# First part of a layer's head: rows scaled ahead of the transposes, and small products packed into column and row groups

## Chip, cores and metric

One core of a Trainium2 chip runs the whole kernel. The metric is the device time of one execution in microseconds (us), median of several runs; less is better.

## What is computed

One layer over 256 latent tokens and 256 context tokens of width 1024. The part that the change touches is the beginning: RMS norm with adaptive scale and shift, the combined input projection, and the forget gates, which come out of a low-rank product.

```python
def rms_norm(x, w):
    y = x32 * lax.rsqrt(jnp.mean(x32 * x32, axis=-1, keepdims=True) + EPS)
    return (y * w).astype(x.dtype)

mod     = silu(c)     @ w_ada + b_ada          # shift, scale, gate, twice
mod_ctx = silu(c_ctx) @ w_ada + b_ada
hn_ctx  = rms_norm(ctx, norm1_w) * (1 + csc1) + csh1
hn      = rms_norm(x,   norm1_w) * (1 + sc1)  + sh1
p = hn @ w_in                                  # q, k, v, r, low-rank gates, conv
z = (z_low @ up + bias)                        # z_low has rank 16 per direction
log_a = log_sigmoid(z) / 16
# then: chunked gated linear attention | gated short convolution -> w_out -> residual
# then: RMS norm -> top-4-of-32 mixture of experts (clamped SwiGLU) -> residual -> RMS norm
```

All arithmetic is fp32, except for the gather of tokens into experts.

## The kernel before

Each engine has its own program; semaphores order them. Weights come as tiles of 128 x 8 x 512 (2 MB) into six slots of a ring, which SyncE fills in the order of HEAD_LOADS (lines 51 to 58). A tile's load waits for the job, or for the partial sum, that used its slot before. The first tiles are ada2, ada0 (scale and shift, first half), the q/k tile, ada3, ada1 (second half), then v. TensorE's results go through eight PSUM banks. `plan_jobs` gives every piece of TensorE's work a bank; a job waits until the bank's previous job was read.

The head runs so. ScalarE loads c, c_ctx and two bias vectors as rows and makes a sigmoid (569). It squares the rows of x and then of the context with a running sum (576) and takes the root (579). VectorE makes silu (756), copies the transposed columns (760, 761), takes the reciprocal of the root (765) and multiplies the identity by it (770), which gives a diagonal matrix for each of four groups of 128 tokens: groups 0 and 1 are x, 2 and 3 the context. TensorE transposes the small rows (job cT, 1234), and multiplies each block of 128 x 128 tokens by its diagonal (1252), which transposes and scales in one product (jobs xT00 to xT31, banks 2 to 5 in turn). VectorE copies the x banks to hnT (775), ScalarE those of the context.

Then `conditioning(a)` (1262) multiplies the two conditioning columns by an ada tile, in four column groups of 32, `modulation(half)` (1273) turns the result into columns, and VectorE (783 to 798) and ScalarE (597) apply it to hnT, four of the eight blocks k per half. `low_rank(half)` (1286) multiplies hnT by the 32 gate columns w_aa: each k goes to its own column group with all 512 tokens, so the four partial sums lie below one another in one bank, are copied to aT (601, 128 x 512), and are added when `z` (1329) contracts over all 128 rows with up_blk, in which the gate weights stand four times. Between them stand the q/k products `qk(g, half)` (1301), which need 4 blocks k each. After z come the value products (1226), and the partial sums of the later ada tiles, which VectorE forms (830, 833) and TensorE adds up over rows (1244).

An instruction of TensorE in fp32 stands in the trace as two passes, two records; a transpose as one.

Of the kernel before, what the change touches and what calls it, by code (L numbers as in the profile page):

```python
# [81 lines left out]
def plan_jobs():  # L82
# [4 lines left out]
    def job(name, banks):  # L87
        n = turn.get(banks, 0)
        turn[banks] = n + 1
        add_job(name, banks[n % len(banks)])  # L90

    job("cT", (7,))
    for g in range(4):
        for half in range(2):
            job(f"xT{g}{half}", (2, 3, 4, 5))
# [9 lines left out]
    for g in range(4):  # L105
        job(f"z{g}", (7, 2))
    job("v0", (4, 5, 6))
# [55 lines left out]
def hybrid_layer(nc, x, c, ctx_tok, c_ctx, w_ada, b_ada, norm1_w, w_in, a_up_f, a_bias_f, a_up_b, a_bias_b,  # L163
# [3 lines left out]
    with ExitStack() as stack:  # L167
# [38 lines left out]
        def there(name, kb, shape, dt=F32):  # L206
            return at(name, shape, dt, offset=loop_at + int(kb * KB))
# [32 lines left out]
        table = there("table", 60, [1, ICOLS + 1 + E], I32)  # L240
        aT = there("aT", 62, [P, 2 * SEQ])
        keep = there("keep", 62, [P, HEADS, 2, CH])
# [7 lines left out]
        ada_sb = there("ada_sb", 68, [P, 2, 2, P])  # L250
        diag = there("diag", 70, [P, 4, P])
        q_dec = there("q_dec", 68, [P, 4, SEQ])
# [67 lines left out]
        def sem(name):  # L320
            return stack.enter_context(nc.semaphore(name))

        def sems(name, n):
# [18 lines left out]
        mod_step, mod_ready = sem("mod_step"), sem("mod_cols")  # L342
        sq_done, rs_sqrt, rs_done, diag_done = (
            sem(n) for n in ("squares", "roots", "rstd_ready", "diag_ready"))
        hn_x, hn_c = sem("hn_x_ready"), sem("hn_ctx_ready")
# [45 lines left out]
        def filled(ins, name):  # L391
            ins.then_inc(full[JOBS[name][0]], 1)
# [167 lines left out]
        def _(act):  # L560
# [6 lines left out]
            act.dma_start(rows0[64:72, :], norm1_w[0].rearrange("(k p) -> k p", p=P)).then_inc(l_rows, 16)  # L567
            act.wait_ge(l_rows, 64)
            act.activation(c_sig[:, :], rows0[0:2 * KC, :], ACT.Sigmoid).then_inc(c_sigd, 1)

            act.wait_ge(pool_step, at_step["cols"])
            for pair, (tokens, arrived) in enumerate(((h1, l_x), (ctx_rows, l_ctx))):
                act.wait_ge(arrived, 32)
                for t in range(2):
                    m = 2 * pair + t
                    act.activation(sq_out[:, :], tokens[:, t, :], ACT.Square,
                                   accum_out=sums[:, m:m + 1]).then_inc(sq_done, 1)
                    act.wait_ge(sq_done, m + 1)
                act.activation(rstd[:, 2 * pair:2 * pair + 2], sums[:, 2 * pair:2 * pair + 2], ACT.Sqrt,
                               bias=eps_col[:, 0:1], scale=1.0 / D).then_inc(rs_sqrt, 1)  # L580

            for g in (2, 3):
# [17 lines left out]
            act.wait_ge(aa_rest, 3)  # L600
            was_read(copy(aT[:, :], ps[:, :]), "aa")
            for g in range(4):
# [149 lines left out]
        def _(dve):  # L752

            dve.memset(c_st[:, :, :], 0.0).then_inc(c_zero, 1)
            dve.wait_ge(c_sigd, 1)
            dve.tensor_tensor(rows0[0:2 * KC, :], rows0[0:2 * KC, :], c_sig[:, :], ALU.mult).then_inc(c_silud, 1)
            ps = await_job(dve, "cT")
            dve.wait_ge(c_zero, 1)
            for s in range(2):
                dve.tensor_copy(c_st[:, :, s:s + 1], ps[:, s * KC:(s + 1) * KC].unsqueeze(2)).then_inc(c_ready, 1)  # L760
            was_read(dve.tensor_copy(cols0[:, :], ps[:, 0:72]), "cT")

            for pair in range(2):
                dve.wait_ge(rs_sqrt, pair + 1)
                dve.reciprocal(rstd[:, 2 * pair:2 * pair + 2], rstd[:, 2 * pair:2 * pair + 2]).then_inc(rs_done, 1)
                dve.wait_ge(rs_done, pair + 1)
                if pair == 0:
                    dve.wait_ge(pool_step, at_step["ident"])
                for g in (2 * pair, 2 * pair + 1):
                    dve.tensor_scalar(diag[:, g, :], ident[:, :], rstd[:, g:g + 1], None, ALU.mult)\  # L770
                        .then_inc(diag_done, 1)
            for g in (0, 1):
                for half in range(2):
                    ps = await_job(dve, f"xT{g}{half}")
                    was_read(dve.tensor_copy(hnT[:, 0, 4 * half:4 * half + 4, g * P:(g + 1) * P],
                                             ps[:, :].rearrange("p (k t) -> p k t", k=4)), f"xT{g}{half}")
            dve.wait_ge(c_ready, 2)
# [441 lines left out]
        def _(pe):  # L1219
# [9 lines left out]

            pe.wait_ge(pool_step, at_step["ident"])  # L1230
            pe.wait_ge(c_silud, 1)
            pe.wait_ge(l_rows, 64)
            ps = await_bank(pe, "cT")
            filled(pe.transpose(ps[:, 0:72], rows0[:, :], ident[0:72, 0:72]), "cT")

            partial = {4: g1_bc[:, 0:NT], 5: g1_bc[:, NT:2 * NT], 6: mod[:, 1, 0:NT], 7: mod[:, 1, NT:2 * NT],
                       8: mod[:, 0, 0:NT], 9: mod[:, 0, NT:2 * NT], 10: g2h[:, :], 11: scaled[:, :]}

            def ada_sum(a):
# [4 lines left out]
                filled(pe.matmul(ps[:, :], ones[:, :], partial[a], start=True, stop=True), f"ada{a}")  # L1244

            for g in range(4):
                pe.wait_ge(diag_done, g + 1)
                for half in range(2):
                    ps = await_bank(pe, f"xT{g}{half}")
                    for k in range(4):  # L1250
                        cols = slice((4 * half + k) * P, (4 * half + k + 1) * P)
                        ins = pe.matmul(ps[:, k * P:(k + 1) * P], (h1, ctx_rows)[g // 2][:, g % 2, cols], diag[:, g, :],  # L1252
                                        start=True, stop=True)
                    filled(ins, f"xT{g}{half}")
# [23 lines left out]
            def low_rank(half):  # L1278
                if half == 0:
                    pe.wait_ge(l_aa, 16)  # L1280
                    await_bank(pe, "aa")
                for k in range(4 * half, 4 * half + 4):
                    pe.wait_ge(hn_x, k + 1)
                    pe.wait_ge(hn_c, k + 1)
                    q = k % 4
                    ins = pe.matmul(aa_ps[32 * q:32 * q + 32, :], w_aa[:, k, :], hnT[:, :, k, :],
                                    start=(half == 0), stop=(half == 1), skip_group_check=True)
                    if 4 <= k < 7:
                        ins.then_inc(aa_rest, 1)
                if half:  # L1290
                    filled(ins, "aa")
# [26 lines left out]
            qk(2, 0)  # L1318
            qk(3, 0)
            conditioning(1)  # L1320
            modulation(1)
            low_rank(1)
            for g in range(4):
                qk(g, 1)
            after_read(pe, "aa")
            pe.wait_ge(l_up, 128)
            for g in range(4):
                ps = await_bank(pe, f"z{g}")
                filled(pe.matmul(ps[:, :], aT[:, g * P:(g + 1) * P], up_blk[:, :], start=True, stop=True), f"z{g}")
            tile_landed(v_tile)  # L1330
# [377 lines left out]
```

## Time and profile before

| | us |
|---|---|
| median of 3 runs (1190.02 to 1191.06) | 1190.75 |
| the profiled execution, whole | 1188.78 |
| its span, first to last instruction | 1187.0 |
| TensorE busy in it | 1098.6 |
| VectorE / ScalarE / GpSimd busy | 313.2 / 159.1 / 31.4 |

The profile shows one execution. Its chain is the work that ended last, followed back from the end: each piece was released by the one before. A landing is the time from the start of a DMA's issue until its data are there. TensorE's clock as granted has two levels, 1.2 GHz (0.5) and 2.4 GHz (1.00).

### The profile page before, as it was taken

The numbers are of one execution on the slowest core, as the hardware profiler recorded it, in microseconds if no ns is written. First come the engines' busy times: TensorE is split into PE (matmuls) and PEld (weight loads), VectorE is DVE, ScalarE is ACT, GpSimd is POOL, SyncE is SP. The second block draws the span as 40 slices with busy tenths as digits, with TensorE's granted clock in tenths as the row PEclk, the third lists the DMA queues.
The fourth block names the chain that finished last, engine by engine and source line by source line (L and its number), as shares of the span: only waits on it lengthen the run. The fifth ranks groups of instructions, "written<-read, shape, count | busy, mean of one in ns | idle before, by whom it ended". The sixth has DMA issues, their size and how long they took to land.

```text
span 1187.0 us, 17618 instructions
## 1 busy us (share of the span) xinstructions
PE 1098.6 (93%) x6785; PEld 505.0 (43%) x6786; DVE 313.2 (26%) x768; ACT 159.1 (13%) x345; POOL 31.4 (3%) x69
## 2 busy tenths in 40 slices
PE   5999999899999999999999999999999999999996
PEld 4545884543343344333333343444333333333332
DVE  2287554621111112111111122111211111111113
ACT  4132101300000001100111011000000000000002
POOL 2310001100000000000000000000000000000000
PEclk9999999899999999999999999999999999999999
DMA  9999381379999999999999969999999999999995
GB/s 352 361 371 363 117 318 31 148 324 427 430 427 430 427 430 427 430 427 430 427 430 427 430 239 415 431 427 430 427 430 427 430 427 430 427 430 427 430 427 209
DMA packets 51363, 452.34 MB, mean 381 GB/s; under 512 B 4072, under 2 KB 4288, under 8 KB 26736
## 3 DMA queue, kind: packets, MB, share of 16 engines
q1 hardware_dynamic: 49600, 447.76, 90.5%
q0 software_dynamic: 1632, 4.28, 1.2%
q8 instruction: 13, 0.21, 0.1%
q10 hardware_dynamic: 112, 0.04, 0.0%
q14 instruction: 6, 0.05, 0.0%
HBM read 451.01 MB, written 1.05 MB: 381 GB/s over the span
## 4 chain that ended last, share of the span: by engine, by line
PE 59%; DMA 33%; DVE 5%; issue 1%; ACT 1%; DVEq 0%; ACTq 0%; SPq 0%
DMA ring_gu<-in_w_gu_dram 32%; PE bank L1591 26%; PE bank L1617 11%; PE bank L1400 4%; PE bank L1226 3%; PE bank L1576 3%; PE bank L1457 2%; DVE gu_b L1161 2%; PE bank L1301 2%; PE bank L1606 1%; DVE gu_c L1168 1%; PE bank L1252 1%; DVE act_st L1178 1%; PE bank L1262 1%; PE bank L1647 1%
## 5 line engine op out<-in xcount | busy, mean ns | idle before, releaser
L1591 PE MATMUL bank<-ring_gu,xs 128*64 128x512 f32 x2112 | 479.6, 598 | 18.8 <-DMA ring_gu<-in_w_gu_dram 18.2
L1591 PEld LDWEIGHTS bank<-ring_gu,xs 128*64 128x64 f32 x2112 | 148.0, 137 | 310.9 <-issue 256.3
L1617 PE MATMUL bank<-ring_dn,act_st 128*64 128x512 f32 x1056 | 233.9, 595 | 40.5 <-DVE act_st L1178 40.5
L1617 PEld LDWEIGHTS bank<-ring_dn,act_st 128*64 128x64 f32 x1056 | 87.4, 137 | 161.9 <-issue 161.9
L1145 DVE TENSOR_SCALAR pick<-slot_no,item_pos 128x128 bf16<-128x128 f32 x66 | 18.7, 284 | 413.6 <-PE bank L1647 413.6
L562 ACT ACTIVATE put<-bank 128x256 f32<-128x256 f32 x33 | 12.7, 383 | 682.7 <-PE bank L1647 682.7
L1153 DVE SCALAR_TENSOR_TENSOR y_tok<-bank,slot_w,g2h 128x512 f32<-128x512 f32 x33 | 24.8, 750 | 213.9 <-PE bank L1617 213.9
L1161 DVE TENSOR_TENSOR gu_b<-bank,bias_e 128x512 f32<-128x512 f32 x66 | 45.4, 688 | 119.3 <-PE bank L1606 119.3
L1576 PE MATMUL bank<-y_tok,put 64*128 64x512 f32 x264 | 65.6, 615 | 0.9 <-DVE y_tok L1153 0.9
L1567 PE MATMUL bank<-pick,hn_parts 128*128 128x64 bf16 x1632 | 53.2, 193 | 0.8 <-DVE pick L1100 0.8
L1567 PEld LDWEIGHTS bank<-pick,hn_parts 128*128 128x128 bf16 x1632 | 52.6, 98 | 1.3 <-DVE pick L1100 0.9
L562 ACT ACTIVATE gu_rows<-bank 128x512 f32<-128x512 f32 x66 | 39.4, 597 | 97.0 <-PE bank L1591 97.0
L1606 PEld LDWEIGHTS bank<-ident,gu_rows 128*128 128x128 f32 x264 | 37.0, 210 | 34.5 <-issue 26.8
L1606 PE MATMUL bank<-ident,gu_rows 128*128 128x128 f32 x264 | 49.5, 310 | 1.4
L1400 PE MATMUL bank<-hnT,ring 128*128 128x256 f32 x192 | 42.8, 381 | 0.2 <-DVE states L913 0.2
L1226 PE MATMUL bank<-ring,hnT 128*128 128x512 f32 x96 | 41.9, 592 | 0.0
L1576 PEld LDWEIGHTS bank<-y_tok,put 64*128 64x128 f32 x264 | 22.8, 186 | 43.2 <-issue 43.2
L1400 PEld LDWEIGHTS bank<-hnT,ring 128*128 128x128 f32 x192 | 36.1, 190 | 6.6 <-issue 2.0
L714 ACT ACTIVATE sig<-gu_c 128x256 f32<-128x256 f32 x66 | 27.2, 413 | 39.5 <-DVE gu_c L1166 39.5
L1178 DVE SCALAR_TENSOR_TENSOR act_st<-gu_c,gated 128x256 f32<-128x256 f32 x66 | 28.0, 425 | 2.2
L1457 PE MATMUL bank<-ring,yT 128*128 128x512 f32 x64 | 28.0, 596 | 0.2 <-ACT yT L562 0.2
L1226 PEld LDWEIGHTS bank<-ring,hnT 128*128 128x128 f32 x96 | 18.3, 190 | 22.9 <-issue 22.9
(277 smaller groups left out, 592.9 us busy)
## 6 DMA issues: line engine op xcount, KB each, us to landing
ring_gu<-in_w_gu_dram SPq DMA_DIRECT2D x128, 2048.0 KB, 22.3
ring_dn<-in_w_dn_dram SPq DMA_DIRECT2D x64, 2048.0 KB, 21.3
ring<-in_w_ada_dram SPq DMA_DIRECT2D x12, 2048.0 KB, 20.6
ring<-in_w_in_dram SPq DMA_DIRECT2D x6, 2048.0 KB, 17.4
ring<-in_w_out_dram SPq DMA_DIRECT2D x2, 2048.0 KB, 12.1
ada_bias<-in_b_ada_dram POOLq DMA_DIRECT2D x8, 256.0 KB, 6.1
h<-in_x_dram SPq DMA_DIRECT2D x2, 512.0 KB, 3.8
ctx_rows<-in_ctx_dram SPq DMA_DIRECT2D x2, 512.0 KB, 7.1
```

The lines of the kernel that those rows point to most:

```text
L562: return act.activation(o, i, ACT.Copy)
L714: act.activation(sig[:, n], gu_c[:, n, 0:2, :], ACT.Sigmoid, scale=ALPHA).then_inc(sig_done, 1)
L1161: dve.tensor_tensor(b.rearrange("p q (h t) -> p (q h) t", h=2), flip_ps[n][:, :].rearrange("p (f t) -> p f t", f=8), bias_e[:, 8 * n:8 * n ...
L1178: dve.scalar_tensor_tensor(out=act_st[:, 4 * n:4 * n + 4, :].rearrange("p (f h) t -> p f (h t)", f=2), in0=gu_c[:, n, 2:4, :], scalar=1.0, ...
L1226: ins = pe.matmul(ps, lhs(k), ring[:, head_slot(t), k, cols], start=(k == 0), stop=(k == KC - 1))
L1400: ins = pe.matmul(ps[:, f * SEQ:(f + 1) * SEQ], ring[:, head_slot(t), k, (2 * half + f) * P:(2 * half + f + 1) * P], hnT[:, 0, k, :], star ...
L1457: ins = pe.matmul(ps[:, :], yT[:, k, t * P:(t + 1) * P], ring[:, head_slot(t_out), k, :], start=(k == 4), stop=(k == 3))
L1567: ins = pe.matmul(gather_ps[:, k * TOK:(k + 1) * TOK], hn2_parts[:, t, part, k // 2 * 2 * P + k % 2:(k // 2 + 1) * 2 * P:2], pick[:, t, 0: ...
L1576: ins = pe.matmul(acc[2 * t + h][:, :], put[rows, t * P:(t + 1) * P], y_tok[rows, :], start=False, stop=last, skip_group_check=True)
L1591: ins = pe.matmul(gu_ps[n][h * TOK:(h + 1) * TOK, :], xs[:, GU_K * j + c, :], cols.rearrange("p (a b) -> p a b", b=8)[:, :, 4 * h:4 * h + ...
L1606: ins = pe.transpose(flip_ps[n][:, q * P:(q + 1) * P], gu_rows[:, n, low:low + NT - 3:4], ident[:, :])
L1617: ins = pe.matmul(dn_ps[h * TOK:(h + 1) * TOK, :], act_st[:, DN_K * n + c % 2 * 2 + c // 2, :], ring_dn[:, n, c, h * NT:(h + 1) * NT], sta ...
```

## The change

ScalarE takes one root ahead of everything (its result is not used), then squares and roots for x and the context, and makes the sigmoid only after those. VectorE scales the rows by the reciprocal instead of the identity: x into a new buffer x_scaled, the context in place. TensorE transposes the scaled rows with the plain identity. The transpose of the small rows, cT, stands between groups 1 and 2, and VectorE makes silu after all scaling and copies cT after the four x banks. `low_rank` gives each token group a column group and sums over all eight k in it, so aT is 128 x 128 with the 32 gate columns of token group g in rows 32g to 32g + 31. `z` becomes 16 products of 32 rows by 128 columns, in four row groups, which go to four banks (7, 2, 0, 1). `qk(3, 0)` stands after `modulation(1)`.

```diff
--- before.py
+++ after.py
@@ -89,8 +89,9 @@
         turn[banks] = n + 1
         add_job(name, banks[n % len(banks)])
 
-    job("cT", (7,))
     for g in range(4):
+        if g == 2:
+            job("cT", (7,))
         for half in range(2):
             job(f"xT{g}{half}", (2, 3, 4, 5))
     job("adaP2", (0,))
@@ -103,7 +104,7 @@
     job("adaP1", (1,))
     job("modT1", (7,))
     for g in range(4):
-        job(f"z{g}", (7, 2))
+        job(f"z{g}", ((7, 2, 0, 1)[g],))
     job("v0", (4, 5, 6))
     job("ada4", (1, 0))
     job("v1", (4, 5, 6))
@@ -238,7 +239,7 @@
         up_to = there("up_to", 58, [P, 2, P])
         beyond = there("beyond", 59, [P, 2, P])
         table = there("table", 60, [1, ICOLS + 1 + E], I32)
-        aT = there("aT", 62, [P, 2 * SEQ])
+        aT = there("aT", 62, [P, P])
         keep = there("keep", 62, [P, HEADS, 2, CH])
         up_blk = there("up_blk", 64, [P, 2 * QK])
         scaled = there("scaled", 64, [P, NT])
@@ -248,7 +249,7 @@
         ident_bf = there("ident_bf", 67.5, [P, P], BF16)
         la = there("la", 68, [P, 4, 2 * QK])
         ada_sb = there("ada_sb", 68, [P, 2, 2, P])
-        diag = there("diag", 70, [P, 4, P])
+        x_scaled = there("x_scaled", 16, [P, 2, D])
         q_dec = there("q_dec", 68, [P, 4, SEQ])
         k_inv = there("k_inv", 72, [P, 4, SEQ])
         resid = there("resid", 68, [P, 2, D])
@@ -340,8 +341,8 @@
         ada_part = sem("ada_partial")
         ada_rest, aa_rest = sem("ada_col_groups"), sem("aa_col_groups")
         mod_step, mod_ready = sem("mod_step"), sem("mod_cols")
-        sq_done, rs_sqrt, rs_done, diag_done = (
-            sem(n) for n in ("squares", "roots", "rstd_ready", "diag_ready"))
+        sq_done, rs_sqrt, rs_done, rows_scaled = (
+            sem(n) for n in ("squares", "roots", "rstd_ready", "rows_scaled"))
         hn_x, hn_c = sem("hn_x_ready"), sem("hn_ctx_ready")
         z_step, e_step, ln_step, la_ready = (sem(n) for n in ("z_step", "exp_step", "ln_step", "la_ready"))
         k_ready, bx, qd_ready = sem("k_end_ready"), sem("b_exp"), sem("qk_decayed")
@@ -565,10 +566,8 @@
             act.dma_start(rows0[KC:2 * KC, :], c_ctx.rearrange("(k p) -> k p", p=P)).then_inc(l_rows, 16)
             act.dma_start(rows0[16:64, :], b_ada[0].rearrange("(k p) -> k p", p=P)).then_inc(l_rows, 16)
             act.dma_start(rows0[64:72, :], norm1_w[0].rearrange("(k p) -> k p", p=P)).then_inc(l_rows, 16)
-            act.wait_ge(l_rows, 64)
-            act.activation(c_sig[:, :], rows0[0:2 * KC, :], ACT.Sigmoid).then_inc(c_sigd, 1)
-
             act.wait_ge(pool_step, at_step["cols"])
+            act.activation(rstd[:, 4:5], eps_col[:, 0:1], ACT.Sqrt)
             for pair, (tokens, arrived) in enumerate(((h1, l_x), (ctx_rows, l_ctx))):
                 act.wait_ge(arrived, 32)
                 for t in range(2):
@@ -578,6 +577,8 @@
                     act.wait_ge(sq_done, m + 1)
                 act.activation(rstd[:, 2 * pair:2 * pair + 2], sums[:, 2 * pair:2 * pair + 2], ACT.Sqrt,
                                bias=eps_col[:, 0:1], scale=1.0 / D).then_inc(rs_sqrt, 1)
+            act.wait_ge(l_rows, 64)
+            act.activation(c_sig[:, :], rows0[0:2 * KC, :], ACT.Sigmoid).then_inc(c_sigd, 1)
 
             for g in (2, 3):
                 for half in range(2):
@@ -598,7 +599,7 @@
                                    scale=scale_c[:, k, 1:2]).then_inc(hn_c, 1)
             ps = await_job(act, "aa")
             act.wait_ge(aa_rest, 3)
-            was_read(copy(aT[:, :], ps[:, :]), "aa")
+            was_read(copy(aT[:, :], ps[:, 0:P]), "aa")
             for g in range(4):
                 ps = await_job(act, f"qk{g}")
                 if g < 2:
@@ -752,28 +753,27 @@
         def _(dve):
 
             dve.memset(c_st[:, :, :], 0.0).then_inc(c_zero, 1)
+            for pair in range(2):
+                dve.wait_ge(rs_sqrt, pair + 1)
+                dve.reciprocal(rstd[:, 2 * pair:2 * pair + 2], rstd[:, 2 * pair:2 * pair + 2]).then_inc(rs_done, 1)
+                dve.wait_ge(rs_done, pair + 1)
+                src, out_rows = ((h1, x_scaled), (ctx_rows, ctx_rows))[pair]
+                for t in range(2):
+                    m = 2 * pair + t
+                    dve.tensor_scalar(out_rows[:, t, :], src[:, t, :], rstd[:, m:m + 1], None, ALU.mult)\
+                        .then_inc(rows_scaled, 1)
             dve.wait_ge(c_sigd, 1)
             dve.tensor_tensor(rows0[0:2 * KC, :], rows0[0:2 * KC, :], c_sig[:, :], ALU.mult).then_inc(c_silud, 1)
+            for g in (0, 1):
+                for half in range(2):
+                    ps = await_job(dve, f"xT{g}{half}")
+                    was_read(dve.tensor_copy(hnT[:, 0, 4 * half:4 * half + 4, g * P:(g + 1) * P],
+                                             ps[:, :].rearrange("p (k t) -> p k t", k=4)), f"xT{g}{half}")
             ps = await_job(dve, "cT")
             dve.wait_ge(c_zero, 1)
             for s in range(2):
                 dve.tensor_copy(c_st[:, :, s:s + 1], ps[:, s * KC:(s + 1) * KC].unsqueeze(2)).then_inc(c_ready, 1)
             was_read(dve.tensor_copy(cols0[:, :], ps[:, 0:72]), "cT")
-
-            for pair in range(2):
-                dve.wait_ge(rs_sqrt, pair + 1)
-                dve.reciprocal(rstd[:, 2 * pair:2 * pair + 2], rstd[:, 2 * pair:2 * pair + 2]).then_inc(rs_done, 1)
-                dve.wait_ge(rs_done, pair + 1)
-                if pair == 0:
-                    dve.wait_ge(pool_step, at_step["ident"])
-                for g in (2 * pair, 2 * pair + 1):
-                    dve.tensor_scalar(diag[:, g, :], ident[:, :], rstd[:, g:g + 1], None, ALU.mult)\
-                        .then_inc(diag_done, 1)
-            for g in (0, 1):
-                for half in range(2):
-                    ps = await_job(dve, f"xT{g}{half}")
-                    was_read(dve.tensor_copy(hnT[:, 0, 4 * half:4 * half + 4, g * P:(g + 1) * P],
-                                             ps[:, :].rearrange("p (k t) -> p k t", k=4)), f"xT{g}{half}")
             dve.wait_ge(c_ready, 2)
             after_read(dve, "cT")
             for half in range(2):
@@ -1227,12 +1227,6 @@
                 return ins
 
 
-            pe.wait_ge(pool_step, at_step["ident"])
-            pe.wait_ge(c_silud, 1)
-            pe.wait_ge(l_rows, 64)
-            ps = await_bank(pe, "cT")
-            filled(pe.transpose(ps[:, 0:72], rows0[:, :], ident[0:72, 0:72]), "cT")
-
             partial = {4: g1_bc[:, 0:NT], 5: g1_bc[:, NT:2 * NT], 6: mod[:, 1, 0:NT], 7: mod[:, 1, NT:2 * NT],
                        8: mod[:, 0, 0:NT], 9: mod[:, 0, NT:2 * NT], 10: g2h[:, :], 11: scaled[:, :]}
 
@@ -1243,14 +1237,19 @@
                 ps = await_bank(pe, f"ada{a}")
                 filled(pe.matmul(ps[:, :], ones[:, :], partial[a], start=True, stop=True), f"ada{a}")
 
+            pe.wait_ge(pool_step, at_step["ident"])
             for g in range(4):
-                pe.wait_ge(diag_done, g + 1)
+                if g == 2:
+                    pe.wait_ge(c_silud, 1)
+                    pe.wait_ge(l_rows, 64)
+                    ps = await_bank(pe, "cT")
+                    filled(pe.transpose(ps[:, 0:72], rows0[:, :], ident[0:72, 0:72]), "cT")
+                pe.wait_ge(rows_scaled, g + 1)
                 for half in range(2):
                     ps = await_bank(pe, f"xT{g}{half}")
                     for k in range(4):
                         cols = slice((4 * half + k) * P, (4 * half + k + 1) * P)
-                        ins = pe.matmul(ps[:, k * P:(k + 1) * P], (h1, ctx_rows)[g // 2][:, g % 2, cols], diag[:, g, :],
-                                        start=True, stop=True)
+                        ins = pe.transpose(ps[:, k * P:(k + 1) * P], (x_scaled, ctx_rows)[g // 2][:, g % 2, cols], ident[:, :])
                     filled(ins, f"xT{g}{half}")
             pe.wait_ge(c_ready, 2)
             def conditioning(a):
@@ -1282,11 +1281,11 @@
                 for k in range(4 * half, 4 * half + 4):
                     pe.wait_ge(hn_x, k + 1)
                     pe.wait_ge(hn_c, k + 1)
-                    q = k % 4
-                    ins = pe.matmul(aa_ps[32 * q:32 * q + 32, :], w_aa[:, k, :], hnT[:, :, k, :],
-                                    start=(half == 0), stop=(half == 1), skip_group_check=True)
-                    if 4 <= k < 7:
-                        ins.then_inc(aa_rest, 1)
+                    for g in range(4):
+                        ins = pe.matmul(aa_ps[32 * g:32 * g + 32, 0:P], w_aa[:, k, :], tok(g)(k),
+                                        start=(k == 0), stop=(k == KC - 1), skip_group_check=True)
+                        if k == KC - 1 and g < 3:
+                            ins.then_inc(aa_rest, 1)
                 if half:
                     filled(ins, "aa")
 
@@ -1316,17 +1315,23 @@
             qk(1, 0)
             conditioning(3)
             qk(2, 0)
-            qk(3, 0)
             conditioning(1)
             modulation(1)
+            qk(3, 0)
             low_rank(1)
             for g in range(4):
                 qk(g, 1)
             after_read(pe, "aa")
             pe.wait_ge(l_up, 128)
-            for g in range(4):
-                ps = await_bank(pe, f"z{g}")
-                filled(pe.matmul(ps[:, :], aT[:, g * P:(g + 1) * P], up_blk[:, :], start=True, stop=True), f"z{g}")
+            z_ps = [await_bank(pe, f"z{g}") for g in range(4)]
+            for n in range(4):
+                cols = slice(n * P, (n + 1) * P)
+                for g in range(4):
+                    rows = slice(32 * g, 32 * g + 32)
+                    ins = pe.matmul(z_ps[g][:, cols], aT[rows, :], up_blk[rows, cols], start=True, stop=True,
+                                    skip_group_check=True)
+                    if n == 3:
+                        filled(ins, f"z{g}")
             tile_landed(v_tile)
             values(0)
             ada_sum(4)
```

## Rows read from the trace of the kernel before

**Rows 1.** Chain of waits, the expert loop near its end: start us, us, what.
```profile
1136.73 25.46 DMA ring_gu<-in_w_gu_dram
```
**Rows 2.** Timeline of SyncE: start us, us, engine, line, operation.
```profile
243.03 12.04 SPq L418 DMA_DIRECT2D ring_gu<-in_w_gu_dram  x4
```
**Rows 3.** Chain of waits, the head.
```profile
7.44 1.14 ACT sq_out L576 x2
...
9.77 1.28 ACT L579
11.93 9.76 PE bank L1252 x64
21.69 3.75 PE bank L1262 x128
...
39.02 3.65 PE bank L1301 x16
42.67 2.00 PE bank L1262 x64
46.70 2.49 PE bank L1286 x8
...
59.71 3.70 PE bank L1329 x8
63.41 6.87 PE bank L1226 x16
```
**Rows 4.** Groups by shape, VectorE, 0:130: busy us, mean ns, idle before.
```profile
L775 DVE COPY hnT<-bank 128x512 f32<-128x512 f32 x4 | 2.8, 690 | 1.6 <-PE bank L1252 1.6
...
L830 DVE TENSOR_SCALAR g_bc<-ring,c_st 128x512 f32<-128x512 f32 x2 | 1.0, 485 | 2.0 <-DMA ring<-in_w_ada_dram 2.0
L770 DVE TENSOR_SCALAR diag<-ident,rstd 128x128 f32<-128x128 f32 x4 | 1.0, 285 | 0.1
```
**Rows 5.** Timeline of SyncE, its first issues.
```profile
0.79 0.87 SPq L423 DMA_DIRECT2D h<-in_x_dram  x2
1.71 0.90 SPq L425 DMA_DIRECT2D ctx_rows<-in_ctx_dram  x2
...
11.56 9.13 SPq L438 DMA_DIRECT2D ring<-in_w_ada_dram  x2
```
**Rows 6.** DMA issues in 1.5:2, 2.5:3 and 17:18: count, KB each, us to landing.
```profile
h<-in_x_dram SPq DMA_DIRECT2D x1, 512.0 KB, 4.2
...
ctx_rows<-in_ctx_dram SPq DMA_DIRECT2D x1, 512.0 KB, 7.7
...
ring<-in_w_ada_dram SPq DMA_DIRECT2D x1, 2048.0 KB, 21.6
```
**Rows 7.** Chain of waits, 97 to 125.
```profile
97.24 1.68 PE bank L1350 x16
...
117.12 0.87 PE bank L1369 x8
...
124.91 0.61 PE bank L1382 x16
```
**Rows 8.** Windows, TensorE's products alone: stretch, us, busy (records), clock, DMA share, GB/s.
```profile
11.93:17.00 5.07, 5.07 (x24) 1.00 1.05 392
17.20:21.60 4.40, 4.40 (x41) 1.00 1.05 387
```
**Rows 9.** Timeline around the second modulation, ScalarE's row.
```profile
45.96 2.07 ACT L597 ACTIVATE hnT<-hnT,shift_c,scale_c 128x256 f32<-128x256 f32 x4 [0.97 <-DVE scale_c L791]
```
**Rows 10.** Windows: stretch, us, busy (records) of PE, PEld, DVE, ACT, POOL, clock, DMA share, GB/s.
```profile
214.00:216.00 2.00, 2.00 (x5) 0.95 (x5) 1.96 (x3) 1.40 (x2) 0.93 (x1) 0.72 1.01 434
```
**Rows 11.** Timeline of TensorE, ahead of that stretch.
```profile
210.21 1.94 PE L1493 MATMUL bank<-r_w,h2T 128*128 128x32 f32 x16 [0.34 <-ACT h2T L562]
```
**Rows 12.** Groups by shape, TensorE, 0:30.
```profile
L1273 PE MATMUL bank<-ident,ada_sb 128*128 128x128 f32 x2 | 0.7, 330 | 0.2 <-ACT ada_sb L562 0.2
```

## Prediction

> **What bounds the kernel now.** I read the chain of waits from its end backwards first, then the queue of SyncE, then the head of the chain, and the queues beside it. At the end the chain is a repetition of waits of 25.46 us for weights, each followed by a few products [rows 1]: the expert weights set the pace, and how long they take has nothing to do with the head. Their steady stream starts when SyncE, having waited for the item table, issues expert 1's tiles at 243.03 [rows 2]. So a head that is X us shorter starts that stream X us earlier and ends the kernel X us earlier; nothing later gives it back, as long as the path to the table moves as a whole. In the head the chain is TensorE almost without a break from 11.93 on [rows 3]: the reader sees one line of code follow the next, and each stop is a wait on ScalarE or VectorE of a microsecond or two. The head is therefore a question of what TensorE does and of what stands in front of its first product.
>
> **Part 1, the start.** Before, ScalarE waits for the small rows, makes the sigmoid, squares the two x tiles from 7.44 to 9.77 (2.33 us), loads the root's table (1.28 us) and takes the root; from the root's start at 11.05 (9.77 + 1.28) the reciprocal, the scaled diagonal and the hand-over to the first product at 11.93 take 0.88 us [rows 3], of which the diagonal is 0.285 [rows 4]. After, the table is loaded while x is still arriving. Both x loads are issued in 0.87 us from 0.79 [rows 5], so the second at about 1.2, and it lands 4.2 us later [rows 6]: 5.4. Squares end at 7.75, the root starts at once, and the row scaling starts some 0.55 us later (0.88 less the diagonal and a little hand-over), at 8.3. A scaling of 128x1024 isn't in the trace. At 128 columns such an operation takes 0.285, at 512 0.485 [rows 4]; on that line 1024 takes 0.75, and twice the 512 (0.97) is the other end; I take 0.75, since the line is drawn through two rows of the same operation from the same memory. The x rows are ready at 9.05 and 9.8.
>
> The context decides what follows. Its second load, issued about 2.15, lands 7.7 us later [rows 5, 6]: 9.9. Two squares, 12.2; root and 0.55, 12.75; two scalings, 14.25 (14.7 at the high price). ScalarE then loads the sigmoid's table (1.28 again) and is done by about 14.1, so VectorE, which runs in order, does silu at 14.3 to 14.55. The change thus puts silu, and the transpose cT that TensorE now has between the second and third token group, behind the context's root. Behind silu VectorE copies the four x banks, 0.69 each [rows 4]: 15.3, 16.0, 16.7, 17.4; each releases the bank that a context group waits for, then come the cT copies, which are done before TensorE asks for them at about 18. A transpose of 128x128 costs 0.109 (8 in 0.87 [rows 7]) against 0.21 for the full product (two passes of 0.107 [rows 8]), but here that hardly counts: TensorE follows the bank copies. At the full clock the last group ends at 17.95, at half of it (four transposes in 0.9 us) at 18.95. Conditioning began at 21.69 [rows 3], so it starts 2.7 to 3.7 us earlier.
>
> **The clock** takes part of that back. From 11.93 to 17.0 the records show 24 passes in 5.07 us, 0.211 each; from 17.2 to 21.6 41 in 4.40, 0.107 each [rows 8]. That is 1.2 GHz and then 2.4 GHz, after 5.2 us of products without a break (the granted clock reads 1.00 in both, so here the pace tells). Before, conditioning ran at 2.4 GHz and took 3.75 [rows 3]; after, TensorE has done only transposes, with a hole between 12.6 and 14.7, when conditioning starts. If the clock rises 5.2 us after conditioning starts at 18.95, then 5.2 us do 2.6 us of its work, 1.15 remain, and it ends at 25.3 instead of 25.44: 0.1 gained. If it has risen at 18.95, it ends at 22.7: 2.7 gained. I take the middle of the part that the next step lets through (0.1 to 1.65), 0.9, since some work at 1.2 GHz has gone before.
>
> **A cap.** The tile ada1 is the second of two issues that start at 11.56 and end at 20.7 [rows 5]; its issue begins about 16.9 and it lands 21.6 later [rows 6], at 38.5. Conditioning(1) uses it at 42.67, and the change also moves qk(3,0), 1.82 us (half of the 3.65 at 39.02), behind it [rows 3]: 40.85. So no more than 2.35 us of parts 1 and 2 arrive there, that is 1.7 of part 1.
>
> **Part 2, low-rank products.** Before, four products of 512 columns follow ScalarE's modulation of hnT, 0.52 us apart (2.07 for four [rows 9]), and the last takes 0.9 after its start; 2.49 in the second half as in the first [rows 3]. After, each k has four products of 128 columns in four column groups. That is conditioning's shape, in which 128 passes take 3.75 [rows 3], so a k with its 8 passes costs 0.23. The pace stays ScalarE's, but the tail is 0.23 instead of 0.9: 0.65 saved. The second half's tail is counted below.
>
> **Part 3, qk(3,0) behind modulation(1).** Before, from conditioning(1) at 42.67 to the end of low-rank(1) at 49.19 is 6.52, and qk(3,0) adds 1.82 ahead of it: 8.34 [rows 3]. After, qk(3,0) fills the time in which VectorE and ScalarE make and apply the modulation. It costs nothing as long as that time covers it: TensorE leaves modulation(1) at 45.4 by the old times, would finish qk(3,0) at 47.2, and ScalarE is applying from 45.96 to 48.03 [rows 9]. The end is then 48.03 plus a tail of 0.35, 5.75 after the start: 2.5 saved, with the 0.65 of the tail in it.
>
> **Part 4, gate products.** Before, four products of 128 rows by 512 columns: 3.70 us [rows 3], two of them behind bank reads. After, 16 products of 32 rows by 128 columns in four row groups and four banks, 32 passes. If the groups overlap fully, 32 passes of 0.107 over 4 are 0.9; if the weight loads of 128 columns go one by one, 0.105 each (16 passes of two columns, hence all load, in 1.68 [rows 7]), it is 3.4. The nearest row is chunk_sums, quarters of the array with 64-column loads: 16 passes in 0.61 [rows 7], 0.038 each, less than the 0.053 that half a load would cost, so loads in different groups do overlap. I take 1.4, saving 2.3, bounds 0.3 to 2.8. The Trainium skill (TensorE: Matmul & The Clock Gate, Part 3) has 3.07 times the speed for four row groups at 512 columns; an estimate by it is 3.70 / 3.07 = 1.2 us, and the sum below would be 6.55 instead of 6.35. VectorE reads z only after its first partial sum, which is tied to a tile's landing and so doesn't move with TensorE: z may now wait for it. That wait isn't on the path: the bank that z3 holds is needed again only after values(0), 6.87 us later [rows 3]; without that cover each 1 us late costs 1 us. The smaller aT copy lies beside qk and is worth nothing. The loads of the gate weights and all tile issues depend on jobs that come earlier now, so none is late.
>
> **Sum:** 0.9 + 0.65 + 2.5 + 2.3 = 6.35 us. The profiled execution took 1188.78 (span 1187.0), which becomes 1182.4; it lies 2.0 below the median of 1190.75, which becomes 1184.4. About 0.2% (2.4 us) is what a measurement of this kernel can tell from no change.
>
> **Rivals.**
> Weights one by one: row groups share the load path, part 4 saves only 0.3. For it: a load of 128 columns is as long as its product. Against it: chunk_sums. 1186.4. Chance 0.20.
> Arrivals: the clock is up early, TensorE waits for ada1, 1.7 from part 1 and 2.7 from part 4: gain 7.55, 1183.2. Chance 0.15.
> The clock stays down: transposes don't bring it up, conditioning is all at 1.2 GHz (18.95 + 7.5 = 26.45, 1.0 lost), and qk behind the sparse low-rank products is slow for its first 5.2 us (2.6 lost): 6.35 - 1.9 - 2.6 = 1.85, 1188.9, no change that can be told. For it: the clock fell in 214 to 216 (mean 0.72 [rows 10]), though the engine had no gap there; what had run before were products of 32 columns [rows 11] and transposes. Against: conditioning itself is dense. Chance 0.09. The Trainium skill (TensorE: Matmul & The Clock Gate, Part 4) says that the full clock does not engage for transposes; by that, this rival's first half holds. The row doesn't separate transposes from the small products.
> Slower: small products neither overlap nor hide their loads, each z pass paying like a lone transpose, 0.33 [rows 12]. 32 of them are 10.6 instead of 3.7, 6.9 lost, and the sum is 0.9 + 0.65 + 2.5 - 6.9 = -2.85: 1193.6. It decides from (3.7 + 4.05) / 32 = 0.24 us a pass; chunk_sums stands at 0.038. Chance 0.05.
> Not carried on: the clock also falls where routing is done [rows 10], and a shifted head may put a stretch at 1.2 GHz under denser products, taking back some 3 us: 1187.4. Chance 0.06.
>
> **How the numbers follow.** Forecast 0.45. The range goes from full overlap with the cap reached and a little luck of the clock (gain 8.7) to weights one by one with the clock late (2.4): 1182.0 to 1188.4. Faster is the forecast, weights, arrivals and not carried on (0.45 + 0.20 + 0.15 + 0.06) and 0.01 of the cold case: 0.87; same is the rest of the cold case, 0.08; slower 0.05.
>
> **What would show it.** After, ScalarE's first table load should be the root's, the first transpose start near 9.1, conditioning between 18 and 19, its 128 passes take 3.75 (clock up) to 7.5 (clock down), qk(0,0) start near 28.5. Conditioning(1) to the end of low-rank(1) should be near 5.75, the z products near 1.4, and SyncE's first issue for expert 1 near 236.7. If that issue moves and the end does not, my carrying step is wrong; if it moves by 2 or less, look at the pace of conditioning and of z.

## The result, and the profile after

The changed kernel takes 1187.35 us against 1190.05 for the kernel before, both medians of 20 runs; the ratio is 0.9979 (95% interval 0.9972 to 0.9986). It is faster by 2.5 us by the ratio (2.7 between the medians), not by 6.35; the time lies inside the stated range. The profiled execution has a span of 1184.4, 2.6 below the one before.

The chain of waits of the changed kernel, in the head (start us, us, what; compare [rows 3] and [rows 7]):

```profile
18.86 4.78 PE bank L1261 x128
...
27.67 8.76 PE bank L1300 x16
36.43 1.88 PE bank L1261 x64
...
40.24 2.00 PE bank L1261 x64
...
46.17 10.52 PE bank L1300 x32
56.69 1.10 PE bank L1331 x32
57.80 7.06 PE bank L1226 x16
...
87.18 0.87 PE bank L1238 x2
...
94.83 18.17 DMA ring<-in_w_ada_dram
...
121.73 0.66 PE bank L1387 x8
122.38 7.10 PE bank L1405 x32
```

Three places of this chain in the kernel before, which are not among the rows above:

```profile
30.07 7.06 PE bank L1301 x16
37.13 1.89 PE bank L1262 x64
...
92.59 0.86 PE bank L1244 x2
...
125.52 7.10 PE bank L1400 x32
```

Set side by side, these starts give the gain as it stands at each place: 1.80 us when conditioning ends (25.44 to 23.64), 2.40 when qk starts (30.07 to 27.67), 0.70 when qk(0,0) and qk(1,0) are done (37.13 to 36.43), 3.02 behind the second low-rank half (49.19 to 46.17), 5.61 behind z (63.41 to 57.80), 5.41 at the third column sum (92.59 to 87.18), and 3.14 behind the first chunk sums (125.52 to 122.38). SyncE's issue for expert 1 moves from 243.03 [rows 2] to 240.39, 2.64, and that is what the end shows:

```profile
240.39 12.03 SPq L419 DMA_DIRECT2D ring_gu<-in_w_gu_dram  x4
```

From this issue to the end both kernels take 944.0 us. Over the twelve profiles of this document it is 943.2 to 946.4, so the issue sets the end only to within some 3 us. The head's own steps earned 7.3 us by the end of z, a little more than the sum of 6.35, and most of it was lost in two places: 1.7 in qk, and 2.3 at the first chunk sums.

What happens at the second place stands in the waits of VectorE and of TensorE between 60 and 125 (who waited for whom: us in total, times, longest). First the kernel before, then the changed one:

```profile
DVE g2h L830 <- DMA ring<-in_w_ada_dram: 2.8, 1, 2.8
```

```profile
DVE g2h L830 <- DMA ring<-in_w_ada_dram: 7.7, 1, 7.7
...
PE bank L1387 <- DVE k_inv L884: 1.6, 2, 0.9
```

VectorE waits 7.7 us for a tile, ada10, instead of 2.8. Its partial sum for that tile starts at 113.03 (113.52 before), although everything else on VectorE is 5 us earlier. Behind the partial sum, in VectorE's order, stands the scaling of q and k (880, 884); the two banks it reads are those that the first chunk sums (1387) need. The timeline of the changed kernel:

```profile
113.03 0.49 DVE L830 TENSOR_SCALAR g2h<-ring,c_st 128x512 f32<-128x512 f32 x1 [7.73 <-DMA ring<-in_w_ada_dram]
113.55 5.47 DVE L833 SCALAR_TENSOR_TENSOR g2h<-ring,c_st,g2h 128x512 f32<-128x512 f32 x7
118.94 0.42 DVE L880 SCALAR_TENSOR_TENSOR q_dec<-bank,q_dec 128x256 f32<-128x256 f32 x1
...
120.40 0.66 PE L1387 MATMUL bank<-v_rows,k_end 64*64 64x128 f32 x8 [0.91 <-DVE k_inv L884]
```

How far this wait was from the path before stands in one line of the kernel before: the last scaling ends at 122.2, and TensorE's chunk sums start at 124.91 [rows 7], 2.7 us later.

```profile
121.76 0.42 DVE L884 TENSOR_TENSOR k_inv<-bank,k_inv 128x256 f32<-128x256 f32 x1
```

The tile was issued at 94.83 instead of 100.24 and landed only half a microsecond earlier, because the queue ahead of it is full. In the eight profiles that keep this order of loads and in which VectorE stands for the tile, it was issued at 92.5 to 100.2, and its partial sum starts at 112.6 to 114.7: at 113.4 behind the earliest issue (e5 below) and at 113.5 behind the latest (before). The windows of the changed kernel (stretch, us, busy of TensorE's products, clock, DMA share, GB/s) leave no hole in it:

```profile
90.00:95.00 5.00, 5.00 (x38) 1.00 1.05 393
95.00:100.00 5.00, 5.00 (x16) 1.00 1.05 386
100.00:105.00 5.00, 5.00 (x13) 1.00 1.04 397
105.00:110.00 5.00, 5.00 (x13) 1.00 1.05 387
```

The first place is the clock. Windows of the changed kernel around qk(0,0), in the same columns:

```profile
26.00:28.00 2.00, 1.80 (x33) 0.94 1.05 386
28.00:30.00 2.00, 2.00 (x3) 0.50 1.05 385
30.00:32.00 2.00, 2.00 (x5) 0.71 1.08 393
```

It falls to 1.2 GHz just as qk(0,0) starts, behind the new low-rank products, and is back at about 31; eight products take 8.76 instead of 7.06.

### The profile page after: what moved, and what is told of

The parts are those of the page before. It is cut to its first block, busy times and chain, and to the rows that moved or that the text cites. A ratio compares the mean times of both kernels' runs of the same rounds, so it can differ in the third digit from the quotient of the medians.

```text
span 1184.4 us, 17700 instructions
## 1 busy us (share of the span) xinstructions
PE 1096.0 (93%) x6825; PEld 504.1 (43%) x6826; DVE 314.7 (27%) x768; ACT 159.3 (13%) x346; POOL 31.5 (3%) x69
## 4 chain that ended last, share of the span: by engine, by line
PE 56%; DMA 34%; DVE 7%; issue 1%; ACT 1%; DVEq 0%; SPq 0%; ACTq 0%
DMA ring_gu<-in_w_gu_dram 32%; PE bank L1596 26%; PE bank L1622 11%; PE bank L1405 3%; PE bank L1581 3%; PE bank L1462 2%; PE bank L1226 2%; DVE gu_b L1161 2%; PE bank L1300 2%; DMA ring<-in_w_ada_dram 2%; PE bank L1611 1%; DVE gu_c L1168 1%; PE bank L1261 1%; DVE act_st L1178 1%; DMA ctx_rows<-in_ctx_dram 1%
```

## The experiments

Two theories were tried, which can both hold. **Arrival**: the weight stream sets when ada10 lands, and VectorE's order passes this on to TensorE; the rivals are the amount of VectorE's work, or that TensorE's own path counts throughout. **Clock**: the sparser low-rank products let the clock fall in qk; the rival is that this hangs on the start, or on chance. Ratios are to the kernel before, with 95% intervals.

**VectorE's scaling ahead of the partial sum**, in the changed kernel:

```diff
             ada_scale(8, mod[:, 0, 0:NT], slice(0, NT))
             ada_partial(9)
-            ada_partial(10)
             for t in range(2):
                 ps = await_job(dve, f"qkT{t}")
...
+            ada_partial(10)
             after_read(dve, "dec")
```

> The changed kernel, with VectorE's q and k scaling (the two qkT jobs) moved ahead of its partial sum for tile ada10. Theory arrival: in the changed kernel the weight stream brings ada10 at 113.0 whatever TensorE has saved, and the scaling behind it holds the banks that the first chunk sums need; TensorE then stands 2.2 us. With the order turned TensorE goes through: 2.2 us faster than the changed kernel, about 4.8 us faster than before (ratio 0.996). Rival, VectorE's amount of work: it has the same work to do before the state steps, so the chunk sums are held as long and the time stays at the changed kernel's (ratio 0.998).

Measured 0.9954 (0.9938 to 0.9970). The chain has no wait at the chunk sums any more:

```profile
112.39 6.91 PE bank L1406 x32
119.30 0.61 PE bank L1388 x16
119.91 7.10 PE bank L1406 x32
```

119.91 instead of 122.38 in the changed kernel. The work of VectorE is the same; only its order is not. The rival falls.

**The same move in the kernel before:**

> The kernel before, with the same move of VectorE's scaling ahead of the partial sum for ada10. Theory arrival: before the change TensorE came to the chunk sums at 124.9, some 2.7 us after the scaling was done, so nothing waits there and the time is that of the kernel before (ratio 0.999 to 1.001). Rival, VectorE's order is worth something by itself: the same gain of about 2 us as in the changed kernel (ratio 0.998).

Measured 0.9998 (0.9989 to 1.0007). The order is worth nothing until TensorE comes early enough to run into it. That is why the chain of the kernel before didn't show it.

**The tile earlier, VectorE's order as it is:**

```diff
-              ... ("in", X0, 3, "x1"), ("in", B0, 5, "b1"),
-              ("ada", NT * 10, 0, KC * 7), ("ada", NT * 11, 1, KC * 8), ...
+              ... ("in", X0, 3, "x1"),
+              ("ada", NT * 10, 0, KC * 7), ("in", B0, 5, "b1"), ("ada", NT * 11, 1, KC * 8), ...
```

> The changed kernel, VectorE's order as it is, but tile ada10 is loaded ahead of the tile for b instead of behind it. Theory arrival: ada10 lands one tile, some 5.4 us, earlier, at about 107.6; VectorE has its partial sum and the scaling done by about 116.5, before TensorE comes to the chunk sums at 119.3, and the time is that of e1 (ratio 0.9955). Rival, VectorE's position in its own queue and not the landing: the time stays at the changed kernel's (0.998).

Measured 0.9944 (0.9932 to 0.9956). VectorE's wait ends at 108.73:

```profile
108.73 0.49 DVE L830 TENSOR_SCALAR g2h<-ring,c_st 128x512 f32<-128x512 f32 x1 [4.09 <-DMA ring<-in_w_ada_dram]
```

One tile earlier in the queue is 4.3 us earlier at its end, and the loss at the chunk sums is gone without touching VectorE. It takes both the late tile and the order to lose the time; removing either is enough.

**A delay of 1.72 us in the head:**

```diff
             pe.wait_ge(l_up, 128)
...
+            await_bank(pe, "v0")
+            for _ in range(2):
+                pe.matmul(bank[4][:, :], ident[:, :], h1[:, 0, 0:NT], start=True, stop=True)
             tile_landed(v_tile)
             values(0)
```

> The changed kernel with two products of 512 columns, 1.72 us, put in front of the value products; nobody reads them. Theory arrival: TensorE waits 2.2 us for the scaling at 120 anyway, so the delay is swallowed there: within 0.3 us of the changed kernel (ratio 0.998). Rival, the path is TensorE's work throughout: 1.7 us slower than the changed kernel (ratio 0.9995).

Measured 0.9970 (0.9958 to 0.9982), not slower than the changed kernel; the rival's 0.9995 lies outside the interval. In the profiled execution the clock happened not to fall in qk, so TensorE came to the value products at 57.83 even with the delay (57.80 in the changed kernel without), and left the chunk sums at 122.42 (122.38). This agrees with arrival, and alone it wouldn't show it.

**Fillers on TensorE, with the scaling ahead:**

```diff
                         if k == KC - 1 and g < 3:
                             ins.then_inc(aa_rest, 1)
+                    if k < 3:
+                        filler(1, P)
...
+            def filler(n, cols):
+                for _ in range(n):
+                    pe.matmul(bank[6][:, 0:cols], ident[:, :], h1[:, 0, 0:cols], start=True, stop=True)
...
             modulation(0)
+            filler(1, NT)
```

> The kernel of e1 with filler products on TensorE whose results nobody reads: one of 512 columns behind modulation(0), where TensorE stands 1.4 us, and one of 128 columns behind each of the first three blocks of low_rank(0), where it stands 0.07 to 0.3 us between blocks. Theory clock: the sparser low-rank products let the clock fall at 27.9 and cost 1.7 us in qk; with the fillers it stays at 2.4 GHz, qk(0,0) and qk(1,0) take 7.06 instead of 8.76, and the kernel is 1.7 us faster than e1 (ratio 0.9945). Rival: the fall has nothing to do with these few microseconds (it is bound to the start, which ran at 1.2 GHz until about 21): qk still takes 8.8, and the fillers cost 0 to 0.5 us.

Measured 0.9937 (0.9924 to 0.9949), median 1181.5; the kernel of e1 has 1184.5. This is the lowest ratio here, but its interval overlaps that of e1, so what the fillers do is read from the rows. They stretch the low-rank half to 2.75 us (24.74 to 27.49) instead of 1.9, and qk(1,0) still ends 1.69 earlier, at 34.55 instead of 36.24. The timeline's rows of qk(0,0) and qk(1,0), first with the fillers, then e1:

```profile
27.42 7.13 PE L1303 MATMUL bank<-ring,hnT 128*128 128x512 f32 x16
```

```profile
26.76 9.48 PE L1301 MATMUL bank<-ring,hnT 128*128 128x512 f32 x16 [0.38 <-DMA ring<-in_w_in_dram]
```

The chunk sums are left 1.68 earlier (118.23 against 119.91), as expected; of what else the two profiles differ by, the router's products for the second tile make 1.25 (1.94 instead of 3.19), far from any filler. Nor does this run alone answer the rival, the start: in its execution the clock was already up when conditioning began, at 18.18, before any filler had run. The warm start below answers it better.

**Fillers alone**, in the changed kernel:

> The changed kernel with the fillers of e3 and without the move of VectorE's scaling. Theory arrival: what the steadier clock saves in the head runs into the same wait for ada10, so it is within 0.5 us of the changed kernel up to there (ratio 0.9975 to 0.998). Rival, the fillers alone make e3 faster than e1 and the wait doesn't matter: 2 to 3 us faster than the changed kernel (0.9955).

Measured 0.9998 (0.9988 to 1.0008). The fillers save nothing while ada10 holds the chunk sums, as expected; but the kernel is slower than the changed one, which neither theory said. The head is 2.28 us earlier at z than in the changed kernel (54.41 against 56.69), so TensorE stands 3.5 us in one piece at the chunk sums, and the clock falls there. Waits, chain and windows:

```profile
PE bank L1394 <- DVE k_inv L884: 3.7, 2, 3.5
```

```profile
122.07 1.12 PE bank L1394 x8
123.19 9.15 PE bank L1412 x32
```

```profile
116.00:120.00 4.00, 1.21 (x6) 1.00 0.13 52
120.00:122.00 2.00, 1.12 (x8) 0.62 0.82 180
122.00:124.00 2.00, 1.93 (x10) 0.50 1.01 434
```

TensorE leaves the chunk sums at 123.19, 0.8 later than in the changed kernel, and the next 32 passes take 9.15 instead of 7.10. In this execution the longer wait was paid for a second time behind it; that the other executions lose their time at the same place is not shown.

**A warm start** (the kernel of e3 with 18 products of ident and ones ahead of the first transposes):

> The kernel of e3 with 18 more products of 128 columns that nobody reads, in front of the first transposes, where TensorE stands until 9.3. Theory clock at the start: the full clock is there when the transposes and conditioning run, so conditioning (both tiles) ends at 22.5, where the landing of ada0 at 20.5 lets it end, in every execution; up to 1.2 us faster than e3 where e3's clock rose late (ratio 0.993). Rival: transposes don't hold the clock, it is down again by 15, and nothing changes against e3 (0.9937).

Measured 0.9940 (0.9927 to 0.9953), no better than e3. The x transposes run at the full pace, 16 in 1.97 from 9.47 (3.65 in the changed kernel), then TensorE stands, and the clock falls before conditioning:

```profile
12.00:14.00 2.00, 0.00 (x0) 1.00 1.06 390
14.00:16.00 2.00, 1.29 (x8) 0.88 1.05 386
16.00:18.00 2.00, 2.00 (x11) 0.50 1.04 384
18.00:20.00 2.00, 2.00 (x54) 0.77 1.06 388
```

It is back at about 19, inside conditioning, which ends at 22.60. The e3 it is compared with ended it at 22.61, since its clock had risen early, so this pair can't show what an early rise is worth. With the fillers qk(0,0) and qk(1,0) take 7.13 here too, though the clock rose late.

**The three parts alone**, each in the kernel before: the start (root first, rows scaled, plain transposes, cT moved), the order of qk(3,0), and the groups (low-rank and z).

> The kernel before with the start alone of the change: root first, rows scaled, plain transposes, cT between groups 1 and 2. In the profile of the changed kernel conditioning ends 1.8 us earlier. Low-rank products are the old dense ones here. Theory arrival (the end gains what the head gains up to some 3 us): 1.8 us faster than before (ratio 0.9985). Rival: the clock, which now comes up during conditioning, falls again in qk and takes the 1.7 us back: ratio 0.9995 to 1.

> The kernel before with qk(3,0) alone moved behind modulation(1). Theory arrival: 1.8 us saved between conditioning(1) and the end of low_rank(1), below the some 3 us that the wait for ada10 lets through, so all of it arrives: ratio 0.9985. Rival, the time is hidden by the wait for modulation anyway: no change.

> The kernel before with the low-rank and gate products alone in groups. In the profile of the changed kernel z takes 1.1 instead of 3.7 us and each low-rank half ends some 0.65 earlier: 3.9 together. Theory arrival: only about 3.1 come through, VectorE's wait for ada10 then holds the chunk sums for 0.8 us: 3.1 us faster (ratio 0.9974). With the clock falling behind the sparser low-rank products (theory clock) 1.7 of the 3.9 go in qk: 2.2 us faster (0.998). Rival, the groups don't overlap outside the whole change: no change.

| alone | ratio | interval | us of 1190 |
|---|---|---|---|
| start | 0.9985 | 0.9976 to 0.9995 | 1.8 |
| order | 0.9978 | 0.9969 to 0.9987 | 2.6 |
| groups | 0.9981 | 0.9972 to 0.9990 | 2.3 |
| all three, the change | 0.9979 | 0.9972 to 0.9986 | 2.5 |

The parts add up to 6.7 us, close to the forecast's sum; together they bring 2.5. Each part is known to about 1.1 us only; by the medians they are 0.7, 2.2 and 2.1, 5.0 together, which is still twice the whole. Each alone stays under, or just reaches, what the wait for ada10 lets through: with order alone, where the tile came 1.2 us later than before (114.7), TensorE waits 0.4 us at the chunk sums, with the other two not at all. The profiled executions of the start and of the groups have spans of 1187.3 and 1187.2, no less than the 1187.0 of before, so their gains show over all runs and not in one profile. In that of the start TensorE leaves the chunk sums 1.75 earlier, and the products of the routing, at the lower clock, take 2.1 back. In the profile of the groups alone the clock falls in both qk stretches (7.84 and 11.80 us instead of 7.13 and 10.59), in those of the start and of the order alone, which have the old low-rank products, in neither (7.13, 10.59).

## Why the prediction was wrong

**The step that failed first is "nothing later gives it back", and with it "all tile issues depend on jobs that come earlier now, so none is late".** I followed the end back to the issue for expert 1 and the head to z, and took the stretch between, from 63 to 243, as a block that moves. I held only the early tiles against their landings; the late ones I let move with the jobs that release their slots. But here the landing was set by the tile's place in a full queue, not by its issue: ada10 was issued 5.4 us earlier and landed 0.5 us earlier. I had said of VectorE's first partial sum that it is tied to a landing and doesn't move, and didn't ask it of the later ones. VectorE's wait of 2.8 us for ada10 was in the trace of before, off the path by 2.7 us, and that distance capped what the head could gain. A cap of 2.7 in place of a block that moves gives 1188.0 from 1190.75; the runs have 1187.35. That the wait is the cause is shown twice over: the time comes back with VectorE's order turned and with the tile one place earlier, and the turned order is worth nothing before the change.

**The second step is the clock.** For the start I took 0.9 of gain and measured 1.8: conditioning started at 18.86 (18.95 said) and took 4.78, as the clock came up inside it. That size is one execution's: conditioning ends at 22.0 to 23.7 in the eight profiles with the new start, and at 24.5 to 26.2 in the four with the old. But the fall in qk, which I had only as half of a rival at 0.09, came in the forecast case too and took 1.7. The cause that I had in that rival's words, sparse low-rank products, is only in part shown. For it: qk(0,0) and qk(1,0) took 7.13 in all four profiles with the old, dense ones (before, e2, the start and the order alone) and in all three with fillers (e3, e5, e6), but 7.84 to 9.48 in four of the five with the new ones as they are (changed, e1, e7, groups; 7.13 in e4). Against it as the whole cause: in the groups alone the low-rank products start at 28.33, and the clock has fallen 0.1 us later (windows of TensorE, stretch, us, busy, clock, DMA share, GB/s).

```profile
28.20:28.40 0.20, 0.07 (x4) 1.00 1.11 410
28.40:28.60 0.20, 0.20 (x8) 0.58 1.05 389
```

In e1 it fell at about 24.7, behind the first of the four blocks, which starts at 24.25. What lies before is in both the stand of 1.43 us behind modulation(0), which the old kernels have too, without a fall. The fillers fill the stand and the gaps between the blocks at once, so they don't tell the two apart. What makes the clock fall in one execution and not in another is left open.

**The other terms** were right in mechanism. Part 2: 0.60 in the first half (0.65 said), partly by luck: a block of 8 passes takes 0.42 and not 0.23, but the blocks follow 0.49 apart and not 0.52. Part 3: 5.93 from conditioning(1) to the end of low-rank(1) (5.75), 2.4 saved. Part 4: z takes 1.10 (1.4), 2.6 saved; the groups overlap, and with them their weight loads, so that rival falls, and the slower one with it: 32 passes in 1.10 are 0.034 each, against 0.24 from which it would have decided. An estimate by the Trainium skill (TensorE: Matmul & The Clock Gate, Part 3) had 1.2; measured is 3.70 / 1.10 = 3.4 times the old pace. Of the 3.70 the bank waits that are gone are about 0.2: eight passes at qk's pace (16 in 7.06) would be 3.5. The cap by ada1 is real: in e4 conditioning(1) waits for it until 38.29 (38.5 said), and conditioning(0) for ada0 until 20.51; in the profile of the changed kernel neither decides. A scaling of 128x1024 costs 0.71 (two in 1.42), 0.04 under the line. The first transpose starts at 9.68 instead of 9.1, since ScalarE starts squaring at 5.89, half a microsecond behind the time that I gave for the landing; the context decides the later steps, so this cost nothing.

**Where the gain went**, then: 1.8 + 0.6 + 2.3 + 2.6 earned by z with qk's 1.7 off (5.6), 0.2 in the value products, 2.3 at the chunk sums, and 0.5 in the routing, where the router's products for the second tile took 3.59 instead of 2.98, more of them at the lower clock: 2.6. These products take 1.94 to 3.60 in the twelve profiles, so the 0.5 is one execution's. The rival "not carried on" names 1187.4, and the runs have 1187.35; that is luck, as it wanted some 3 us taken back there.

## What to carry to other kernels

Before a gain is carried to the end, list each wait on a DMA between the edit and the end, on every engine, and ask whether it moves: behind a queue that is full (here 386 to 397 GB/s from 90 to 110) it didn't, and its distance to the path, here 2.7 us, is about the most that an edit ahead of it can bring. Parts that each stay under such a cap show their worth alone and not together, so measure them alone before judging them, and look for the instruction order that puts the late transfer in front of something that others need. Packing small products saves their time (3.70 to 1.10 us in z), but look at the clock of the dense products behind them: here it fell in four of five profiles, and products that nobody reads, put into the stand and the gaps, went with a steady clock in three of three.

## What the runs showed that was not expected

The Trainium skill (TensorE: Matmul & The Clock Gate, Part 4) says that the full clock does not engage for transposes. The trace disagrees in at least three of the seven executions that share the changed kernel's program up to the end of conditioning. In e4 only transposes ran from 9.31 to 18.24, and conditioning's first tile then took 1.95 for 64 passes, the full pace, where the changed kernel needed 4.72 for both. In e3 it took 1.95 as well. In e7 the transpose of the small rows took 0.28 at 14.71, as in e6 behind its warm start, and not 0.38 as in the changed kernel; its granted clock then fell during the second sixteen transposes. The timeline of e4, and the row of e3:

```profile
15.02 3.30 PE L1252 MATMUL bank<-ident,ctx_rows 128*128 128x128 f32 x16 [0.31 <-DVE hnT L770]
18.24 1.95 PE L1261 MATMUL bank<-ring,c_st 128*32 128x128 f32 x64
20.51 1.95 PE L1261 MATMUL bank<-ring,c_st 128*32 128x128 f32 x64 [0.31 <-DMA ring<-in_w_ada_dram]
```

```profile
18.18 1.95 PE L1262 MATMUL bank<-ring,c_st 128*32 128x128 f32 x64
```

So the same instructions in the same order met either clock in different executions, worth up to 2.4 us in qk alone (7.13 against 9.48), as much as the whole change brings; one profile of a head like this one is not enough to price it. And a hole of 3.5 us at the chunk sums cost 2.05 us behind it, in the profile of e5, on top of its own length.
